# Another tile sequence and ranks by kind for an attention planner

## The chip, the cores and the metric

The kernel runs on the 8 cores of one Trainium2 chip. Each core computes one of the 8 sequences of the batch from end to end, and the cores exchange nothing. The metric is the device time of the slowest core, in microseconds. The engines of a core are TensorE (PE), VectorE (DVE), ScalarE (ACT), GpSimd (POOL) and SyncE (SP), each with its own instruction stream, tied by semaphores.

## The reference, cut to what matters

One layer of an encoder block over T = 2064 rows (16 meta rows and 2048 frames of width 1024):

```
h = h + W_out( sig(gA) * W_a(sparse attention) + sig(gB) * W_b(pooling) )
h = h + HierMoE(rmsnorm(h)),   then a last rmsnorm
attention, for each block of 128 queries:
  score  = sum over 8 heads of relu(iq . ik) * iw          (indexer)
  sel    = the 256 best keys of each query, of those its chunk may see
  logits = q_abs . c * scale, masked outside sel;  p = softmax(logits)
  o      = (p . c) through w_uv
```

A query block sees only keys up to itself, so tile j of 128 queries has 16 + 128(j+1) keys: 144 for tile 0, 2064 for tile 15. Tile 0 has fewer than 256 keys and needs no search.

## The kernel before, in words

The program has stages one after the other: reading and projecting x, attention, the gates (L1302 to L1334), routing, experts, and the last norm. The change touches the attention stage alone. Each stage begins on an engine when the stage before has ended on all of them (`attend_ended`).

The attention works on 16 query tiles in the sequence of `ORDER`; place p of the sequence is tile `ORDER[p]`. For each tile:

- *index* (PE, L1026), *relu* (ACT, L1130), *heads* (PE, L1041) and *scored* (ACT, L1139) make the indexer's scores in chunks of up to 512 keys. The buffer `score3` has three places, so *index* and *scored* of place p wait for *fin* of p-3.
- The *search* finds each query's threshold by 16 halvings. *init* (DVE, L1229) takes the maximum, *start* (POOL, L971 to L974) prepares, then 16 rounds of *count* (DVE, L1236: how many scores lie over the middle, over all of the tile's keys) and *narrow* (POOL, L985 and L989; the last one L985 and L994). *fin* (DVE, L1245 and L1247) writes the mask. Even places form one lane and odd places another; each lane searches one tile at a time, so the rounds of two tiles interleave.
- *query* (PE, L1050), *queried* (ACT, L1146), *absorb* (PE, L1060), *absorbed* and *absq* (ACT, L1153 and L1160), *bound* (PE, L1068), *top* (DVE, L1201) and *shift* (DVE, L1206 and L1210) make the queries and the softmax's bound.
- *logit* (PE, L1080 and L1082), *exp* (ACT, L1169) and *value* (PE, L1099) do the attention, two key blocks of 128 at a time. *logit* waits for *fin* of its tile.
- *copied* (ACT, L1176), *divide* (DVE, L1217), *scale* (POOL, L934), *turn* (PE, L1107), *turned* (DVE, L1224), *project* (PE, L1116 and L1117) and *projected* (ACT, L1181) finish it.
- POOL also builds the diagonal weights (*diag*, L923), and issues DMAs that have to do with later stages: 84 *converts* of expert weights (L953 and L956, 512 KB each), gate weights (L998 and L999) and branch weights w_ba and w_bp (L945). A convert waits for the landing of the one 8 before it. The first branch weight is issued behind *fin* of place 14.

The order of all of this on each engine is fixed when the program is built, by `Plan`: a list scheduler. It holds a queue of steps for each kind, and a cost and a latency for each. At every turn it takes the kinds whose first step can begin, finds the soonest, keeps those of the same engine that can begin within `SLACK` of it, and picks one. The engines then execute in that order, and each waits where its operands are late. The search queues of the lanes are named search0 and search1 (init, count, fin), narrow0 and narrow1.

Of the kernel before, what the change touches and what calls it, by code (L numbers as in the profile page):

```python
# [72 lines left out]
def chunks_of(j):  # L73
    S = 16 + 128 * (j + 1)
    n = (S + 511) // 512
    w = (S + 16 * n - 1) // (16 * n) * 16
    return [(c, min(c + w, S)) for c in range(0, S, w)]


ORDER = [0, 2, 8, 11, 15, 14, 10, 12, 5, 9, 4, 13, 7, 6, 3, 1]  # L80
KEYS = [[16] + list(range(ORDER[p] + 1)) for p in range(NT)]
STEPS = [(p, q, ci) for p in range(NT) for q in range(2) for ci in range(ORDER[p] + 2)]
FIRST_STEP = {p: STEPS.index((p, 0, 0)) for p in range(NT)}
# [57 lines left out]
def score_items(p):  # L141
    return [(ch, c0, c1, pair) for ch, (c0, c1) in enumerate(chunks_of(ORDER[p])) for pair in range(4)]


def searched(p):
    return 16 + 128 * (ORDER[p] + 1) > KTOP


def last_pair(p, q):

    return (FIRST_STEP[p] + (q + 1) * (ORDER[p] + 2) - 1) // 2

# [2 lines left out]
    return (p, 0) if q else (p - 1, 1)  # L155


CONVERT_EVERY = 6000.0


class Plan:

    WIDE, SINGLE = [0, 1], [6]
    LATENCY = {'PE': 320, 'ACT': 145, 'DVE': 170, 'POOL': 125}
    SLACK = 0.0
    FIRST = ('index', 'relu', 'heads', 'scored')
    READER = {'index': 'relu', 'logit': 'exp', 'query': 'queried', 'absorb': 'absq', 'bound': 'top', 'turn': 'turned',
              'project': 'projected'}  # L170

    def __init__(self):
# [10 lines left out]
        for what in ('heads', 'index', 'relu'):  # L183
            q[what] = [(what,) + i for i in items]
        q['scored'] = [('scored', p, ch) for p in tiles for ch in range(len(chunks_of(ORDER[p])))]
        for what in ('query', 'queried', 'absorb', 'absorbed', 'absq', 'bound', 'top', 'copied', 'divide', 'turn', 'turned'):
# [107 lines left out]
    def begin(self, s):  # L294
# [5 lines left out]
        if s[0] == 'convert':  # L300
            t = max(t, CONVERT_EVERY * s[1])
        if homes is None:
# [7 lines left out]
    def run(self):  # L310
        while any(self.queues.values()):
            ready = []
            for kind, queue in self.queues.items():
                got = self.begin(queue[0]) if queue else None
                if got is not None:
                    ready.append((got[0], len(ready), kind, got[1], self.needs(queue[0])[0]))
            soonest = min(ready)
            near = [r for r in ready if r[4] == soonest[4] and r[0] <= soonest[0] + self.SLACK]
            t, _, kind, b, engine = min(near, key=lambda r: (r[2] not in self.FIRST, r[0], r[1]))
            s = self.queues[kind].pop(0)  # L320
            self.clock[engine] = t + self.needs(s)[1]
            self.done[s] = self.clock[engine] + self.LATENCY[engine]
            if b is not None:
                self.place[s], self.after[s] = b, self.users[b]
                self.users[b] = (self.READER[s[0]],) + s[1:]
            self.order.append(s)
        return self
# [1977 lines left out]
```

How the kernel before makes its waits and increments, by code:

```python
    def wait_ge(self, sem, value):  # L42
        if value > self.had.get(sem.name, 0):
            self.engine.wait_ge(sem, value)
            self.had[sem.name] = value
# [561 lines left out]
        def sp_read(sp, w):  # L607
            sp.dma_start(out=ident_f, in_=cid_d).then_inc(d_ident, 16)
            sp.dma_start(out=gbc[0], in_=g1_d.partition_broadcast(128)).then_inc(d_g1, 16)
            for s in PLAN_A:
                if s[0] == 'take':
                    n = s[1]
                    rows = tile_rows(n)[0]
                    src = meta_d if n == 0 else x_d[128 * (n - 1):128 * n, :]
                    w.wait_ge(s_xn, n - 3)
                    sp.dma_start(out=xt4[n % 4][0:rows], in_=src).then_inc(d_xt[n % 4], 16)
                elif s[0] == 'consts':
                    sp.dma_start(out=blockbias, in_=cbb_d).then_inc(d_const, 16)
# [6 lines left out]
        def pool_read(pool, w):  # L625
            pool.memset(ckeys[:, 16, 0:128], 0.0)
            pool.memset(eps_t, EPS).then_inc(s_set, 1)
            pool.dma_start(out=wsmall[:, :, 0:128], in_=win_p[:, :, 512:640]).then_inc(d_wsm, 16)
            pool.dma_start(out=wsmall[:, :, 128:136], in_=win_p[:, :, 928:936]).then_inc(d_wsm, 16)
            pool.dma_start(out=wslab, in_=win_p[:, :, 936:1448]).then_inc(d_wsl, 16)
            w.wait_ge(s_xn, 7)
            pool.dma_start(out=wik[:, :, 0:32], in_=win_p[:, :, 896:928]).then_inc(d_wik, 16)
            pool.dma_start(out=w_iq2, in_=win_p[:, :, 640:896]).then_inc(d_wiq, 16)
```

## Time and profile before

| | |
|---|---|
| runs | 1279.49 us median of 3 (1267.2 to 1285.61) |
| profiled execution | 1270.48 us, span 1268.9 us (core 3, the slowest of 8) |
| spans of the cores | 1248.2 to 1268.9 us |
| busy in the span | PE 76%, DVE 60%, ACT 53%, POOL 40% |

The attention stage of core 3 lies between 132.4 us, its first index matmul, and 635.9 us, the end of the last *projected*. The spans are counted from the first instruction of the core; busy time is that of instructions, and idle time is the rest of a stretch. Line numbers are those of the kernel before; in the changed kernel, all lines behind the class `Plan`'s table are higher by 3 (L1236 there is L1239).

### The profile page before, as it was taken

What the parts mean: (1) busy time and instruction counts of PE and PEld (TensorE: products, weight loads), DVE (VectorE), ACT (ScalarE), POOL (GpSimd) and SP (SyncE); (2) the same over time, 40 slices, a digit from 0 to 9 for tenths busy, and PEclk for the clock granted to TensorE, in tenths of its full rate; (3) what the DMA queues carried; (4) which work ended last, traced back from release to release, by engine and by line L of the source; (5) the groups of instructions that cost most, each with busy time, mean ns of one, the idle gap of its engine ahead of it and who ended that gap; (6) DMA issues with size and microseconds to landing.
All of it is one profiled execution on the core that took longest, in us unless ns stands there. A gap on an engine that the chain in (4) does not pass through costs nothing.

```text
span 1268.9 us, 22953 instructions; the slowest of 8 cores (1248.2 to 1268.9 us)
## 1 busy us (share of the span) xinstructions
PE 968.9 (76%) x7254; PEld 562.0 (44%) x7254; DVE 758.7 (60%) x1255; ACT 669.8 (53%) x1022; POOL 507.2 (40%) x925
## 2 busy tenths in 40 slices
PE   1888778888999889797799999896466978788000
PEld 1554433443545455565544444343355756565000
DVE  2647388999898989876323433357522333233695
ACT  4944777887878988585622222365122533333342
POOL 1128676555566766577511100022034343342122
PEclk9989898999999999898989999998668898888555
DMA  9603487566556566589999450262249999996895
GB/s 195 161 2 40 51 97 100 93 97 101 84 84 93 93 99 92 79 119 120 128 169 114 63 73 1 92 230 111 75 154 322 291 313 306 313 312 234 263 328 219
DMA packets 72141, 187.53 MB, mean 148 GB/s; under 512 B 16696, under 2 KB 28472, under 8 KB 65872
## 3 DMA queue, kind: packets, MB, share of 16 engines
q0 software_dynamic: 49136, 87.35, 41.9%
q1 hardware_dynamic: 18272, 86.05, 21.8%
q10 hardware_dynamic: 4608, 12.58, 2.5%
q8 instruction: 63, 1.03, 0.3%
q14 instruction: 62, 0.51, 0.1%
HBM read 222.93 MB, written 88.08 MB: 245 GB/s over the span
## 4 chain that ended last, share of the span: by engine, by line
PE 49%; DMA 14%; issue 11%; ACT 10%; DVE 8%; POOL 6%; ACTq 0%; POOLq 0%; SPq 0%; DVEq 0%
PE ps L1313 9%; DMA R<-u_rows,R 8%; DMA R<-y_rows 4%; PE ps L1099 4%; PE ps L1787 4%; PE ps L1080 4%; PE ps L1082 4%; ACT R L1130 3%; PE ps L1804 3%; PE ps L1041 3%; PE ps L1665 3%; PE ps L1302 2%; PE ps L1307 2%; PE ps L821 2%; PE ps L1026 2%
## 5 line engine op out<-in xcount | busy, mean ns | idle before, releaser
L1236 DVE TENSOR_SCALAR_CACHE_REDUCE R<-R 128x656 bf16<-128x656 f32 (+14 forms) x240 | 335.5, 1425 | 51.1 <-POOL R L989 47.8
L1169 ACT ACTIVATE R<-ps,R 128x1024 bf16<-128x1024 f32 x152 | 168.1, 1115 | 53.3 <-PE ps L1082 43.1
L1130 ACT ACTIVATE R<-ps 128x800 bf16<-128x800 f32 (+14 forms) x176 | 142.8, 846 | 26.8 <-PE ps L1026 18.7
L1901 DVE COPY R<-ps 128x512 f32<-128x512 f32 x64 | 44.2, 690 | 128.4 <-PE ps L1804 127.5
L1080 PE MATMUL ps<-R 128*128 128x512 bf16 x304 | 117.8, 387 | 2.8 <-ACT R L1169 2.3
L1082 PE MATMUL ps<-R 128*128 128x512 bf16 x304 | 117.6, 387 | 0.0
L985 POOL TENSOR_SCALAR R<-R 128x1 f32<-128x1 f32 x240 | 78.1, 325 | 98.6 <-DVE R L1236 95.5
L1313 PE MATMUL ps<-R 128*128 128x512 bf16 x512 | 116.9, 382 | 0.0
L1787 PE MATMUL ps<-R 128*128 128x192 bf16 x1024 | 105.0, 261 | 8.4 <-issue 7.6
L1787 PEld LDWEIGHTS ps<-R 128*128 128x128 bf16 x1024 | 91.9, 104 | 31.5 <-issue 24.5
L1332 DVE TENSOR_TENSOR R<-R,ps 128x512 f32<-128x512 f32 x64 | 44.0, 688 | 103.5 <-ACT R L1322 71.2
L1041 PE MATMUL ps<-R 128*128 128x400 bf16 (+14 forms) x352 | 90.6, 348 | 19.6 <-ACT R L1130 17.5
L989 POOL TENSOR_SCALAR R<-R 128x1 f32<-128x1 f32 x225 | 86.1, 383 | 39.1 <-POOL R L985 38.0
L1099 PE MATMUL ps<-R 128*128 128x129 bf16 x1216 | 94.5, 223 | 8.0 <-ACT R L1169 6.4
L1099 PEld LDWEIGHTS ps<-R 128*128 128x128 bf16 x1216 | 76.7, 99 | 34.1 <-issue 28.2
L1313 PEld LDWEIGHTS ps<-R 128*128 128x128 bf16 x512 | 50.5, 99 | 61.6 <-issue 2.1
L1720 POOL DMA_INDIRECT y_rows<-R x32 | 31.9, 996 | 108.6 <-DVE R L1901 73.3
L1804 PE MATMUL ps<-R 128*128 128x512 bf16 (+1 forms) x256 | 72.4, 407 | 1.7 <-ACT R L1866 1.6
L1763 PE MATMUL ps<-R 128*128 128x128 bf16 x384 | 36.8, 255 | 45.4 <-DMA R<-u_rows,R 44.1
L1866 ACT COPY R<-ps 128x512 f32<-128x512 f32 x64 | 37.4, 584 | 62.8 <-PE ps L1804 61.1
L1026 PE MATMUL ps<-R 32*128 32x400 bf16 (+14 forms) x352 | 60.3, 349 | 12.5 <-ACT R L1130 6.9
L1843 ACT COPY R<-ps 128x1024 bf16<-128x1024 bf16 x32 | 31.7, 1014 | 65.3 <-PE ps L1763 65.2
(205 smaller groups left out, 1761.7 us busy)
## 6 DMA issues: line engine op xcount, KB each, us to landing
R<-expert_bf SPq DMA_DIRECT2D x32, 1024.0 KB, 10.8
R<-x SPq DMA_DIRECT2D x32, 512.0 KB, 6.0
expert_bf<-w_eg POOLq DMA_DIRECT2D x32, 512.0 KB, 6.2
expert_bf<-w_eu POOLq DMA_DIRECT2D x32, 512.0 KB, 6.4
expert_bf<-w_ed POOLq DMA_DIRECT2D x32, 512.0 KB, 6.4
R<-expert_bf SPq DMA_DIRECT2D x32, 512.0 KB, 11.9
R<-y_rows SPq DMA_DIRECT2D x16, 1024.0 KB, 29.6
out<-R ACTq DMA_DIRECT2D x16, 512.0 KB, 12.1
```

What stands on the lines that cost most here:

```text
L989: pool.tensor_scalar(out=mids[:, n:n + 1], in0=dds[:, n - 1:n], scalar1=Wc[:, n:n + 1], scalar2=mids[:, n - 1:n], op0=ALU.subtract, op1=AL ...
L1026: last = pe.matmul(wide[:, 512 * i:512 * i + c1 - c0], lhsT=iqT_all[32 * a_:32 * a_ + 32, g_, 128 * j:128 * (j + 1)], rhs=ikT[32 * a_:32 * ...
L1041: last = pe.matmul(banks[PSS][:, 0:c1 - c0], lhsT=diag2[p % 2][:, h, :], rhs=rbuf[ITEM_AT[(p, k)] % 2][:, i, 0:c1 - c0], start=(h == 0), s ...
L1080: pe.matmul(o, lhsT=cnT[:, kc0:kc0 + 128], rhs=qabs2[p % 2][:, 4 * q:4 * q + 4, :], start=True, stop=False)
L1082: last = pe.matmul(o, lhsT=mask, rhs=mk_ap(ident_bf, 0, [[pstep(ident_bf), 128], [0, 4], [1, 128]]), start=False, stop=True)
L1099: done = pe.matmul(acc[:, c0:c0 + 129], lhsT=pT[g // 2 % 2][:, h0:h0 + 128], rhs=ckeys[:, KEYS[p][ci], 0:129], start=False, stop=last and ...
L1130: act.activation(out=rbuf[at % 2][:, :, 0:c1 - c0], in_=v3(pairs[plan.place[('index', p, k)]][:, 0:1024], 512)[:, :, 0:c1 - c0], func=AF.R ...
L1169: act.activation(out=pT[n % 2], in_=pairs[plan.place[('logit', n)]][:, 0:1024], func=AF.Exp, scale=ATTN_SCALE, bias=negsh[:, p % 2:p % 2 + ...
L1236: dve.tensor_scalar(out=junk2[p % 2][:, 0:S], in0=score3[p % 3][:, 0:S], scalar1=mids[:, n - 1:n], scalar2=None, op0=ALU.is_ge, op1=ALU.ad ...
L1313: last = pe.matmul(banks[set_ + 2 + i][:, 0:512], lhsT=wt[:, kc, n4 * 128:(n4 + 1) * 128], rhs=uT[:, kc, c0:c0 + 512], start=(kc == 0), st ...
L1787: last = pe.matmul(banks[2 + 2 * (x_ % 2) + i][:, CAP * fh:CAP * (fh + 1)], lhsT=wbuf[x_ % 4][:, c_:c_ + 128], rhs=xTm[x_ % 4][:, kc, :], ...
L1804: last = pe.matmul(banks[6 + hh][lo:hi, 0:512], lhsT=hd[:, f, t0:t1_], rhs=wt[:, c_:c_ + 512], start=(f == 0), stop=(f == 1))
```

## The change

`ORDER` is another permutation of the same 16 tiles. `CONVERT_EVERY` (the spacing that the planner gives to the converts) goes from 6000 to 5700 ns. `SLACK` goes from 0 to 150 ns, and the choice among the steps within it goes by a table of ranks by kind (5 where a kind is not named) in place of one set of kinds that went first. No instruction is added or removed, apart from its order and from how steps are paired where a tile ends in the middle of a wide logit.

```diff
-ORDER = [0, 2, 8, 11, 15, 14, 10, 12, 5, 9, 4, 13, 7, 6, 3, 1]
+ORDER = [0, 1, 2, 11, 4, 10, 7, 8, 9, 13, 5, 15, 12, 14, 6, 3]
...
-CONVERT_EVERY = 6000.0
+CONVERT_EVERY = 5700.0
...
-    SLACK = 0.0
-    FIRST = ('index', 'relu', 'heads', 'scored')
+    SLACK = 150.0
+    RANK = dict(relu=0, heads=0, scored=0, project=0, absq=0, value=0, index=3, projected=3, top=3, narrow1=3,
+                bound=3, narrow0=3, query=3, logit=7, shift=7, absorbed=7, search0=9, scale=9, diag=9, turned=9,
+                absorb=9)
...
-            t, _, kind, b, engine = min(near, key=lambda r: (r[2] not in self.FIRST, r[0], r[1]))
+            t, _, kind, b, engine = min(near, key=lambda r: (self.RANK.get(r[2], 5), r[0], r[1]))
```

Three places show how the order moves. In these rows the last numbers are the size of the output; for a count it is partitions by keys, so 128x400 is tile 2, 128x272 tile 1, 128x528 tile 3, 128x912 tile 6.

**DVE at the start of the attention.** Before, behind the *fin* of tile 0:

```order
L1247 TENSOR_SCALAR R<-R 128x144
L1229 TENSOR_REDUCE R<-R 128x1
L1236 TENSOR_SCALAR R<-R 128x400 x4
L1201 TENSOR_REDUCE R<-ps 128x1
L1236 TENSOR_SCALAR R<-R 128x400 x4
L1229 TENSOR_REDUCE R<-R 128x1
L1201 TENSOR_REDUCE R<-ps 128x1
L1236 TENSOR_SCALAR R<-R 128x400
L1206 TENSOR_TENSOR R<-R 128x1
L1210 TENSOR_SCALAR R<-R 128x1
L1236 TENSOR_SCALAR R<-R 128x1168
```

With the change:

```order
L1250 TENSOR_SCALAR R<-R 128x144
L1232 TENSOR_REDUCE R<-R 128x1
L1204 TENSOR_REDUCE R<-ps 128x1
L1239 TENSOR_SCALAR R<-R 128x272 x2
L1232 TENSOR_REDUCE R<-R 128x1
L1239 TENSOR_SCALAR R<-R 128x272
L1239 TENSOR_SCALAR R<-R 128x400
L1239 TENSOR_SCALAR R<-R 128x272
L1239 TENSOR_SCALAR R<-R 128x400
L1204 TENSOR_REDUCE R<-ps 128x1
L1239 TENSOR_SCALAR R<-R 128x272
```

Tile 2 was searched alone for eight rounds, and then beside tile 8 (1168 keys). Now tiles 1 and 2 are searched side by side, until tile 11 (1552 keys) comes.

**DVE at the end of the attention.** Before, at the *fin* of tile 3 (528 keys):

```order
L1236 TENSOR_SCALAR R<-R 128x528
L1236 TENSOR_SCALAR R<-R 128x272
L1245 TENSOR_SCALAR R<-R 128x16
L1247 TENSOR_SCALAR R<-R 128x528
L1236 TENSOR_SCALAR R<-R 128x272 x2
L1201 TENSOR_REDUCE R<-ps 128x1
L1236 TENSOR_SCALAR R<-R 128x272
```

With the change, at the *fin* of tile 6 (912 keys) and to the last one:

```order
L1250 TENSOR_SCALAR R<-R 128x912
L1204 TENSOR_REDUCE R<-ps 128x1
L1239 TENSOR_SCALAR R<-R 128x528
L1227 COPY R<-ps 128x512
L1220 RECIPROCAL R<-R 128x4
L1239 TENSOR_SCALAR R<-R 128x528 x2
L1204 TENSOR_REDUCE R<-ps 128x1
L1239 TENSOR_SCALAR R<-R 128x528
L1209 TENSOR_TENSOR R<-R 128x1
L1213 TENSOR_SCALAR R<-R 128x1
L1227 COPY R<-ps 128x512
L1220 RECIPROCAL R<-R 128x4
```

Before, 15 counts of tile 1 stand behind the last *fin* of another tile. Now 5 counts of tile 3 do; 11 others of tile 3 stand before it, among 10 of tile 6.

**POOL at the branch weights.** Before:

```order
L945 DMA R<-w_ba 128x4x1024
L985 TENSOR_SCALAR R<-R 128x1
L989 TENSOR_SCALAR R<-R 128x1
L953 DMA expert_bf<-w_eg 128x2048
L945 DMA R<-w_bp 128x4x1024
L985 TENSOR_SCALAR R<-R 128x1
L989 TENSOR_SCALAR R<-R 128x1
```

With the change:

```order
L988 TENSOR_SCALAR R<-R 128x1
L992 TENSOR_SCALAR R<-R 128x1
L956 DMA expert_bf<-w_eu 128x2048
L948 DMA R<-w_ba 128x4x1024
L948 DMA R<-w_bp 128x4x1024
L988 TENSOR_SCALAR R<-R 128x1
L992 TENSOR_SCALAR R<-R 128x1
L937 TENSOR_TENSOR R<-R 128x256
```

Before, 14 *narrow* steps (pairs of L985 with L989 or L994) of tile 1 stand behind w_bp; now 5 of tile 3 do.

## Rows read from the trace of the kernel before

**Rows 1.** The page's first line and the spans of the dies.

```profile
span 1268.9 us, 22953 instructions; the slowest of 8 cores (1248.2 to 1268.9 us)
```

**Rows 2.** Windows of core 3: stretch, length, busy us per engine, granted clock, DMA share, GB/s.

```profile
132.40:160.00 27.60, 22.83 (x193) 12.72 (x194) 7.72 (x22) 22.30 (x40) 17.74 (x41) 0.92 0.52 59
160.00:220.00 60.00, 46.73 (x324) 21.38 (x323) 51.79 (x89) 44.34 (x65) 38.94 (x96) 0.89 0.76 98
220.00:400.00 180.00, 160.85 (x1295) 83.43 (x1293) 170.08 (x205) 146.78 (x182) 103.98 (x243) 0.97 0.58 92
400.00:545.00 145.00, 127.81 (x1106) 73.31 (x1103) 130.34 (x213) 115.46 (x157) 95.40 (x230) 0.96 0.63 92
545.00:590.00 45.00, 41.16 (x397) 26.56 (x397) 32.01 (x77) 33.92 (x45) 33.76 (x82) 0.97 1.00 122
590.00:622.90 32.90, 25.68 (x245) 18.17 (x242) 13.74 (x49) 19.30 (x25) 21.36 (x49) 0.88 1.02 130
622.90:635.90 13.00, 7.17 (x72) 4.51 (x69) 2.05 (x7) 5.69 (x8) 3.92 (x7) 0.98 0.98 109
132.40:635.90 503.50, 432.24 (x3616) 240.06 (x3616) 407.73 (x656) 387.80 (x517) 315.09 (x743) 0.95 0.69 97
635.90:806.00 170.10, 168.75 (x768) 75.79 (x768) 64.78 (x95) 39.41 (x66) 13.41 (x19) 0.98 0.53 77
```

**Rows 3.** Waits of DVE, 132.4 to 636: who for whom, us, times, longest.

```profile
DVE R L1236 <- POOL R L989: 47.8, 66, 3.7
```

**Rows 4.** Timeline of DVE, tile 1's counts alone: start us, length us, idle before.

```profile
613.90 0.50 DVE L1236 TENSOR_SCALAR_CACHE_REDUCE R<-R 128x272 bf16<-128x272 f32 x1 [1.15 <-POOL R L989]
...
615.56 0.50 DVE L1236 TENSOR_SCALAR_CACHE_REDUCE R<-R 128x272 bf16<-128x272 f32 x1 [1.15 <-POOL R L989]
```

**Rows 5.** Groups by shape, stage, counts: busy us, mean ns, idle before.

```profile
L1236 DVE TENSOR_SCALAR_CACHE_REDUCE R<-R 128x656 bf16<-128x656 f32 x16 | 14.3, 891 | 0.4 <-POOL R L989 0.4
L1236 DVE TENSOR_SCALAR_CACHE_REDUCE R<-R 128x400 bf16<-128x400 f32 x16 | 10.0, 627 | 10.0 <-POOL R L989 8.2 <-POOL R L974 1.7
L1236 DVE TENSOR_SCALAR_CACHE_REDUCE R<-R 128x272 bf16<-128x272 f32 x16 | 7.9, 492 | 9.8 <-POOL R L989 9.6 <-POOL R L974 0.2
L1236 DVE DVE_READ_ACCUMULATOR R<-R 128x1 f32 x240 | 19.9, 83 | 0.0
```

**Rows 6.** The same view of DVE from 545 to 584 us.

```profile
L1236 DVE TENSOR_SCALAR_CACHE_REDUCE R<-R 128x912 bf16<-128x912 f32 x12 | 13.9, 1161 | 3.6 <-POOL R L989 3.4
L1236 DVE TENSOR_SCALAR_CACHE_REDUCE R<-R 128x528 bf16<-128x528 f32 x14 | 10.6, 759 | 7.5 <-POOL R L989 7.1 <-POOL R L974 0.3
```

**Rows 7.** Groups of POOL from 132.4 to 160 us.

```profile
L923 POOL TENSOR_TENSOR R<-R 128x256 bf16<-128x256 f32 x15 | 8.8, 610 | 0.0
L989 POOL TENSOR_SCALAR R<-R 128x1 f32<-128x1 f32 x7 | 2.6, 378 | 1.2 <-POOL R L985 1.2
L985 POOL TENSOR_SCALAR R<-R 128x1 f32<-128x1 f32 x7 | 2.1, 303 | 4.1 <-DVE R L1236 4.0
```

**Rows 8.** Timeline of DVE: the first count of the stage.

```profile
146.21 0.63 DVE L1236 TENSOR_SCALAR_CACHE_REDUCE R<-R 128x400 bf16<-128x400 f32 x1 [1.71 <-POOL R L974]
```

**Rows 9.** Timeline of POOL and PE: w_bp's issue, and the gates' first matmuls.

```profile
592.83 0.81 POOL L945 DMA_DIRECT2D R<-w_bp  x1
636.38 1.87 PE L1302 MATMUL ps<-R 128*128 128x512 bf16 x4 [1.14 <-ACT R L1181]
638.04 1.91 PE L1307 MATMUL ps<-R 128*128 128x512 bf16 x4
```

**Rows 10.** DMA issues of short windows, KB, us to landing: at 592, 440 and 610 us.

```profile
R<-w_bp POOLq DMA_DIRECT2D x1, 1024.0 KB, 26.6
...
expert_bf<-w_ed POOLq DMA_DIRECT2D x1, 512.0 KB, 6.0
...
expert_bf<-w_eg POOLq DMA_DIRECT2D x1, 512.0 KB, 24.6
```

**Rows 11.** DMA issue of the whole page: the longest landing among large loads of POOL.

```profile
R<-w_out POOLq DMA_DIRECT2D x1, 2048.0 KB, 30.9
```

## The prediction

> **What bounds the kernel now.** I began with the page and its span [rows 1], and then cut core 3's span into windows by stage, since the change can only move the attention stage (132.4 to 635.9 us, 503.5 us). Behind it, the gates keep PE busy for 168.75 of 170.1 us [rows 2]: they start when attention ends, and neither their work nor that of later stages changes. So the question is the length of the attention stage.
>
> Over the stage DVE is busy 407.73 us, ACT 387.80, PE 432.24 and POOL 315.09 [rows 2]. PE's number flatters it: its matmuls overlap and their ends are modelled. Reading DVE by stretches tells more [rows 2]. From 220 to 400 us it is busy 170.08 of 180 us: there DVE is the end of everything. Outside this stretch it idles: 19.9 us up to 160, 8.2 up to 220, 9.9 up to 400, 14.7 up to 545, 13.0 up to 590, 19.2 up to 622.9 (the *fin* of the last tile) and 10.9 in the last 13 us, 95.8 us in all. The waits of DVE say why: 47.8 us of them are counts that wait for POOL's *narrow* [rows 3]. A tile alone in its lane pays 1.15 us of idle DVE for each round [rows 4]; beside a long tile that gap is filled by the other lane's count.
>
> The stage is therefore DVE's work, which is the same for any sequence of tiles, plus DVE's idle time. I price the idle time of the new order by stretches, from rows of this trace.
>
> **The front (first 87.6 us, idle 28.1 now).** Before, the first count comes at 146.2 us [rows 8], 13.8 us into the stage, and then tile 2 runs eight rounds alone. In the new order tile 1 comes second. Its scores need one chunk of 272 keys in place of 400, so I take the first count 11 us in, 9.5 of them idle. Then tiles 1 and 2 run 16 rounds side by side. DVE's part of a round is 0.49 + 0.63 for the counts, 2 x 0.08 for the accumulator reads [rows 5] and some 0.25 of other steps: 1.54 us. A lane's own trip is 0.63 + 1.15 = 1.78 us. POOL's part is two narrows of 0.30 + 0.17 + 0.38 us, the 0.17 being the gap of 1.2 us over 7 times, so 1.70, and one other piece of about 0.61 (diag, scale or a convert) [rows 7]: 2.3 us. POOL decides here, and DVE idles 0.76 us in each of 16 rounds, 12 us. The remaining 40 us go at the rate of 160 to 220 (8.2 of 60): 5.4. Sum 27, against 28.1. The bounds are 23 (no other piece, each round 2.0 us) and 38 (two more pieces per round, 3.0 us).
>
> **The tail (43.1 us idle now, from 545).** This is where the order changes most. Before, tile 6 is searched beside tile 3, and then tile 1 alone for 15 rounds: 32.9 us of which DVE works 13.7 [rows 2], an idle 1.28 us per round. Now tile 3 runs 11 rounds beside tile 6 and 5 alone. The pair of the same widths is in the trace: from 545 to 584, 12 counts of 912 keys and 14 of 528 had 3.6 + 7.5 = 11.1 us of idle before them [rows 6], 0.93 per round. So 11 x 0.93 = 10.2, 5 x 1.28 = 6.4, and the last stretch from *fin* to the end, 10.9 now, becomes 13, since tile 3 has five key blocks where tile 1 has three (4 more steps, two exps of about 1.1 us). Sum 29.6, a gain of 13.5. Bounds 26 (the last stretch unchanged, solo rounds at the bare 1.15) and 33 (the backlog of tile 14's logits lengthens the end by three more exps).
>
> **The middle.** DVE's busy time there is 407.7 less the front's (87.6 - 27 = 60.6) and the tail's: 11 rounds of 39/12 - 0.93 = 2.32, 5 of 13.74/15 + 0.27 = 1.19, and 2.4 at the end, 33.9. That leaves 313 us, where 300.4 stand now with 24.6 idle. In the new middle every pair has at least one tile of 1040 keys or more, as from 220 to 400, where idle is 9.92 per 170.08 busy; I take that rate, 18.3 us, and add 2.9 for tile 4 (656 keys) beside tile 11: its count of 0.89 + 0.08 leaves 0.18 of the 1.15 open in 16 rounds [rows 4, 5]. Sum 21.2. The bounds are 16 (the ranks feed the lanes better than before) and 35 (the rate of 400 to 545, 14.66 per 130.34).
>
> **The sum.** 27 + 21.2 + 29.6 = 77.8 us of idle in place of 95.8: attention ends 18 us earlier. With all three upper bounds it is 106, 10 us later than now; with all lower ones 65, 31 earlier.
>
> **POOL's DMAs.** Spacing converts at 5.7 us in place of 6 adds none. Their 0.6 us issues stay on POOL between narrows; in the middle, where POOL is busy 104 of 180 us [rows 2], that is covered by its own slack; without that slack it would cost up to 0.6 us a convert. The branch weights do move. w_bp is issued at 592.8 and lands 26.6 us later [rows 9, 10], at 619.4; L1307, its first reader, starts at 638.0, so 18.6 us of cover. Now 5 narrows follow w_bp in place of 14: 5 x (0.84 + 1.28) + 15 = about 26 us to the end of attention, and 2 more to its reader. Cover shrinks to about 1.5 us. I charge 1 us for it; bounds 0 and 7 (a landing like that of w_out, 30.9, and some queue [rows 11]). PE is queued behind this wait, and with it the gates. The Trainium skill ("DMA: Bandwidth & Descriptors", Anatomy of one DMA) fits a GpSimd DMA as 2.0 us plus the bytes over 436 GB/s. By that estimate w_bp's 2 MB would land in about 7 us and the charge would be 0; the measured 26.6 us differs by far, with the DMA engines fully used at that time, and the measurement decides.
>
> Net gain: 18 - 1 = 17 us. The profiled execution took 1270.5 us, so it would take 1253.5. That execution lies 9 us under the median of the three runs and 5.2 under the mean of all four. I add 6.5 for the level of a median: **1260 us**.
>
> **The rivals.**
> 1. *POOL bounds the front and the middle stays ragged.* Rounds of tiles 1 and 2 take 3.0 us (front idle 38), the middle runs halfway to the poorer rate (28). For it: a new pair of short tiles has no filler, and POOL was already busy 17.7 of 27.6 us at the start [rows 2]. Against: POOL idled 4.0 us before L985 there [rows 7]. Idle is then 96, gain 0 less 1: about 1276 us; halfway cases 1268. Chance 0.17.
> 2. *The gates wait for w_bp.* Landing 33 us instead of 26.6 costs 6: 1266 us. For it: converts' landings rose from 6.0 to 24.6 us in the tail [rows 10]. Against: w_ba and w_bp now have no convert between them. Chance 0.08.
> 3. *The ranks feed DVE better than any row shows.* Middle idle 12 to 16, front 23: the gain is 26 to 30, about 1249 us. For it: waits on PE and ACT within the middle are short ones that another choice can remove. Chance 0.14.
> 4. *Slower: converts outrun the DMA engines and block POOL.* The place is the tail's convert, which waits for the landing of the one 8 before it, 8 x 5.7 = 45.6 us earlier. From 545 on the DMA share is 1.00 [rows 2]. Once landings exceed 45.6 us, POOL stands, and all narrows behind it, by the excess at each convert. To turn 17 us of gain into a loss of 10, the excesses of the last six converts must sum to 27, landings of 50 us. For it: the share and the rise to 24.6 [rows 10]. Against: that is half of the point where it decides. Time 1287 us. Chance 0.03.
> 5. *PE's clock.* Now the granted clock falls from 0.96 to 0.88 as DVE's solo rounds thin out PE's work from 590 [rows 2]. It is one of two levels at any instant, 2.4 or 1.2 GHz, so 0.88 is about a quarter of the stretch at 1.2. In a denser tail it could stay at 2.4, which I price within the forecast: at most 3 us. The Trainium skill ("TensorE: Matmul & The Clock Gate", What's actually happening) says that the throttled state is the default and that activity releases it; by it those 3 us would come, and the trace agrees in the direction of the change (0.97 while PE is busy 41.2 of 45 us, 0.88 at 25.7 of 32.9).
>
> **How the numbers follow.** The forecast (gain 8 to 24) has 0.58, and the rivals 0.17, 0.08, 0.14 and 0.03. The cases of a smaller gain reach to 1277, and rival 3 to 1245; the range 1245 to 1277 leaves out the slower case, the worst of rival 1 and the best of rival 3, with the spread of a median of a few runs (half a per cent) counted in. About 2% (25.6 us, a time under 1254 or over 1305) is what a measurement of this kernel can tell from no change. Rival 3 gives most of its 0.14 to faster, and the upper edge of the forecast some 0.08 more: 0.20 faster. Slower by 2% needs rival 4 at its full size: 0.02. The rest, 0.78, is within 2%.
>
> **What would show it.** Right: in the profile of the changed kernel the stage from the first L1029 to the last L1184 lasts 485 to 488 us; DVE idles about 27 us in its first 88; the last *fin* comes about 15 us before its end; the waits of counts for POOL fall from 47.8 us to about 40; the gates start within 2 us of the end of attention, and last 170 us as now. Wrong: a front with over 35 us of idle DVE (rival 1), a PE wait for w_bp before L1310 (rival 2), idle POOL before converts in the tail (rival 4), or DVE idle under 16 us in the middle (rival 3). If the stage shortens as said and the time does not, a later stage took it back, which I do not expect.

## The result: 1.5% faster, 1255 us against 1277

The changed kernel takes 1254.98 us (median of 4 runs, 1250.37 to 1258.96), the kernel before, beside it, 1276.99 us (median of 4). The ratio is 0.985, with a 95% interval of 0.981 to 0.990. The interval lies wholly under 1, and the gain is less than 2%. The forecast was 1260 us, in a range of 1245 to 1277. The profiled execution took 1254.57 us against 1270.48, 15.9 us less; the prediction's sum said 17 less. Some executions of these kernels run some per cent longer, at a lower granted clock of TensorE: every ratio here is taken without them, while the medians of the experiments are over all executions.

The page of the changed kernel begins with the span; below it the busy tenths of DVE and the granted clock of PE in 40 slices of 31 us each, and the group of all *counts* (busy us, mean ns of one | idle before them and what ended it).

```profile
span 1253.0 us, 22954 instructions; the slowest of 8 cores (1230.0 to 1253.0 us)
...
DVE  3557467889999999988333333356632323224695
...
PEclk9999876789999999999999999998669889889555
...
L1239 DVE TENSOR_SCALAR_CACHE_REDUCE R<-R 128x272 bf16<-128x272 f32 (+13 forms) x240 | 335.3, 1425 | 33.9 <-POOL R L992 31.1
```

The attention stage lies in the fifth to the twentieth slice: DVE stands at 9 from the tenth to the seventeenth, and climbs to that from 4 over the front. The windows of core 3 by stretch of the attention stage show the same in numbers (columns as in [rows 2]: stretch, length, busy us of PE, PEld, DVE, ACT, POOL, granted clock, DMA share, GB/s). The stage begins at 135.3 and ends at 627.1 us.

```profile
135.30:162.90 27.60, 23.44 (x190) 13.59 (x191) 10.71 (x35) 21.89 (x39) 20.23 (x51) 0.87 0.44 72
162.90:222.90 60.00, 47.23 (x275) 19.48 (x272) 43.56 (x91) 36.93 (x55) 45.52 (x112) 0.70 0.69 91
222.90:402.90 180.00, 158.98 (x1286) 83.87 (x1287) 166.96 (x254) 145.34 (x198) 120.14 (x286) 0.94 0.64 96
402.90:564.00 161.10, 150.50 (x1330) 85.50 (x1329) 151.46 (x193) 137.00 (x174) 94.89 (x215) 1.00 0.70 101
564.00:598.00 34.00, 33.17 (x334) 21.86 (x331) 27.96 (x63) 27.75 (x34) 25.54 (x62) 1.00 1.04 116
598.00:611.00 13.00, 9.82 (x97) 6.62 (x97) 5.39 (x16) 8.69 (x11) 6.40 (x15) 1.00 1.02 133
611.00:627.10 16.10, 11.29 (x114) 7.43 (x111) 2.28 (x8) 9.41 (x12) 3.54 (x6) 0.93 0.79 130
135.30:627.10 491.80, 434.42 (x3616) 238.34 (x3616) 408.32 (x656) 387.01 (x517) 316.26 (x744) 0.93 0.70 99
627.10:797.00 169.90, 167.89 (x768) 75.57 (x768) 65.40 (x95) 39.45 (x65) 13.46 (x19) 0.99 0.47 75
```

The work of DVE is the same (408.3 us against 407.7 in [rows 2]), so what the stage lost it lost in idle time: 83.5 us in place of 95.8. Taking the third column of busy times from the lengths, the idle time is 16.9 + 16.4 in the front, 13.0 + 9.6 in the middle, 6.0 + 7.6 + 13.8 in the tail.

| idle DVE, core 3, us | before | predicted | after |
|---|---|---|---|
| front, the first 87.6 us | 28.1 | 27 | 33.3 |
| middle | 24.6 | 21.2 | 22.7 |
| tail, from 545 us before and 564 us after | 43.1 | 29.6 | 27.5 |
| sum | 95.8 | 77.8 | 83.5 |

The waits of DVE in the stage (who for whom: us, times, longest) show what went: the counts waited 47.8 us for POOL's *narrow* [rows 3], and now wait 31.1. Nearly all of that went in the tail, as the last two rows show: the first is the tail before (545 to 635.9 us), the second the tail now (564 to 627.1).

```profile
DVE R L1239 <- POOL R L992: 31.1, 59, 2.1
DVE R L1227 <- PE ps L1110: 11.8, 8, 3.1
DVE R L1232 <- ACT R L1142: 10.8, 3, 6.0
...
DVE R L1236 <- POOL R L989: 20.5, 24, 3.7
...
DVE R L1239 <- POOL R L992: 4.5, 7, 1.2
```

Core 3's attention is 11.7 us shorter. Over the eight cores of the two profiled executions the mean of the stage went from 504.5 to 490.3 us, 14.2 less; the gates took 171.4 and 170.3, routing 125.3 in both, and the experts 234.0 and 229.5. The experts' share needs a repetition, which the first two runs below are.

### The profile page after: what moved, and what is told of

It reads as the page before. It is cut to its first block, busy times and chain, and to the rows that moved or that the text cites. A ratio compares the mean times of both kernels' runs of the same rounds, so it can differ in the third digit from the quotient of the medians.

```text
span 1253.0 us, 22954 instructions; the slowest of 8 cores (1230.0 to 1253.0 us)
## 1 busy us (share of the span) xinstructions
PE 970.5 (77%) x7254; PEld 558.1 (45%) x7254; DVE 759.3 (61%) x1255; ACT 669.6 (53%) x1022; POOL 508.1 (41%) x925
## 4 chain that ended last, share of the span: by engine, by line
PE 53%; issue 11%; DMA 11%; ACT 9%; DVE 8%; POOL 5%; another core or an unknown queue 1%; SPq 1%; ACTq 0%; POOLq 0%; DVEq 0%
PE ps L1316 9%; PE ps L1790 5%; DMA R<-u_rows,R 5%; PE ps L1102 5%; PE ps L1083 4%; PE ps L1085 4%; PE ps L1044 4%; ACT R L1133 3%; PE ps L1807 3%; DMA R<-y_rows 3%; PE ps L1668 3%; DMA R<-x 3%; PE ps L1305 2%; PE ps L1310 2%; PE ps L1029 2%
## 5 line engine op out<-in xcount | busy, mean ns | idle before, releaser
L1239 DVE TENSOR_SCALAR_CACHE_REDUCE R<-R 128x272 bf16<-128x272 f32 (+13 forms) x240 | 335.3, 1425 | 33.9 <-POOL R L992 31.1
L1133 ACT ACTIVATE R<-ps 128x800 bf16<-128x800 f32 (+14 forms) x176 | 144.1, 845 | 29.1 <-PE ps L1029 19.4
L1083 PE MATMUL ps<-R 128*128 128x512 bf16 x304 | 115.8, 381 | 1.2 <-DVE R L1250 0.4
L1316 PE MATMUL ps<-R 128*128 128x512 bf16 x512 | 116.1, 380 | 0.0
L1085 PE MATMUL ps<-R 128*128 128x512 bf16 x304 | 115.6, 380 | 0.0
L1044 PE MATMUL ps<-R 128*128 128x400 bf16 (+14 forms) x352 | 97.8, 368 | 18.7 <-ACT R L1133 13.1
L1325 ACT ACTIVATE R<-ps 128x512 f32<-128x512 f32 x32 | 19.1, 598 | 88.5 <-PE ps L1316 88.5
L1715 POOL DMA_INDIRECT R<-u_rows,R x48 | 49.4, 1028 | 39.5 <-DVE R L1621 24.8
## 6 DMA issues: line engine op xcount, KB each, us to landing
R<-y_rows SPq DMA_DIRECT2D x16, 1024.0 KB, 26.2
```

Of the source, the lines that this page charges most:

```text
L1044: last = pe.matmul(banks[PSS][:, 0:c1 - c0], lhsT=diag2[p % 2][:, h, :], rhs=rbuf[ITEM_AT[(p, k)] % 2][:, i, 0:c1 - c0], start=(h == 0), s ...
L1083: pe.matmul(o, lhsT=cnT[:, kc0:kc0 + 128], rhs=qabs2[p % 2][:, 4 * q:4 * q + 4, :], start=True, stop=False)
L1085: last = pe.matmul(o, lhsT=mask, rhs=mk_ap(ident_bf, 0, [[pstep(ident_bf), 128], [0, 4], [1, 128]]), start=False, stop=True)
L1133: act.activation(out=rbuf[at % 2][:, :, 0:c1 - c0], in_=v3(pairs[plan.place[('index', p, k)]][:, 0:1024], 512)[:, :, 0:c1 - c0], func=AF.R ...
L1239: dve.tensor_scalar(out=junk2[p % 2][:, 0:S], in0=score3[p % 3][:, 0:S], scalar1=mids[:, n - 1:n], scalar2=None, op0=ALU.is_ge, op1=ALU.ad ...
L1316: last = pe.matmul(banks[set_ + 2 + i][:, 0:512], lhsT=wt[:, kc, n4 * 128:(n4 + 1) * 128], rhs=uT[:, kc, c0:c0 + 512], start=(kc == 0), st ...
```

## The experiments

Each mean of a stage below is that of the eight cores in the profiled execution. Each ratio is to the kernel before, timed beside the experiment. The edits are shown against the changed kernel, except where the text says otherwise.

### Both kernels once more

Two copies, unchanged; the first is the kernel before, the second the changed one.

> The kernel before once more, for its stages. Of the 15.9 us between the two profiled executions, core 3's attention stage gave 11.7, and the mean over the cores was 14.2; the experts' stage was 4.5 us shorter in the mean (234.0 to 229.5) though its code is the same. Theory A (the experts' stage varies from execution to execution): here its mean over the cores is anywhere from 228 to 236 us, and attention is 504 us as before, within 2. Theory B (the change shortens the experts' stage): its mean is 233 to 235 here, and 229 to 230 in the changed kernel again.

> The changed kernel once more, timed. Attention 490 us in the mean over the cores, within 2. Theory A: the experts' stage differs from 229.5 by some us either way. Theory B: 229 to 230 again. Ratio to the kernel before 0.983 to 0.988.

Before: 1269.34 us in this one execution, attention 503.9, experts 233.9. Changed: 1258.08 us, ratio 0.987 (0.983 to 0.992), attention 489.6, experts 234.2. The attention stage repeats within 0.7 us in both kernels, 14.3 us apart here. The experts' stage does not: 229.5 in the first profile of the changed kernel, 234.2 in the second. So what repeats is a shorter attention stage; the 4.5 us of the experts in the first comparison are within what that stage varies by.

### The tile sequence alone

The edit is against the kernel before, which keeps its spacing of 6000 and its rule.

```diff
-ORDER = [0, 2, 8, 11, 15, 14, 10, 12, 5, 9, 4, 13, 7, 6, 3, 1]
+ORDER = [0, 1, 2, 11, 4, 10, 7, 8, 9, 13, 5, 15, 12, 14, 6, 3]
```

> The new tile sequence alone, with SLACK 0, the old set of kinds that go first, and converts at 6000 ns. Theory 1 (the gain is that of DVE's idle time at the ends, which the sequence sets, as the prediction had it): attention 10 to 14 us shorter than before, ratio about 0.99, DVE idle after the last fin of a long tile as in the changed kernel. Theory 2 (sequence and ranks only work together: with the old rule ACT and PE spend the first 100 us on other steps than the scores, so that a search waits for its tile): no gain or a loss, attention 505 to 520 us, with more DVE idle in the middle.

1308.21 us, ratio 1.025 (1.016 to 1.034): slower than the kernel before. The attention stage takes 533.9 us, 29 more than before and 14 more than the worst that was expected. Windows of its core 3, the front, the next 200 us, the middle (up to the last count of tile 14, as 564 us in the changed kernel) and the tail's rounds, the stretch from the last *fin* to the end, and the stage:

```profile
132.90:220.50 87.60, 70.45 (x435) 31.36 (x436) 46.87 (x116) 55.78 (x88) 58.35 (x145) 0.69 0.61 79
220.50:420.50 200.00, 165.88 (x1267) 86.51 (x1265) 167.31 (x257) 140.35 (x190) 122.59 (x291) 0.85 0.56 88
220.50:602.30 381.80, 327.59 (x2612) 176.30 (x2610) 331.19 (x463) 283.83 (x372) 222.46 (x524) 0.90 0.62 92
602.30:645.80 43.50, 40.59 (x399) 26.41 (x397) 27.55 (x68) 34.44 (x42) 27.13 (x65) 1.00 0.98 129
645.80:668.50 22.70, 17.32 (x176) 11.90 (x174) 3.31 (x12) 15.03 (x18) 5.89 (x10) 0.94 0.34 52
132.90:668.50 535.60, 455.94 (x3616) 245.97 (x3616) 408.92 (x656) 389.07 (x517) 313.83 (x743) 0.88 0.64 91
```

DVE works as long as ever and idles 126.7 us: 40.7 in the front, 32.7 in the next 200 us, where the changed kernel loses 13 in 180, and 19.4 behind the last *fin*. The middle idles 50.6 us in all, and the tail 16.0 + 19.4 = 35.3, still under the 43.1 of the kernel before. A sequence with the shortest tiles first and last is thus not what gains; planned by the old rule and spacing, it loses.

### The ranks alone

```diff
-ORDER = [0, 1, 2, 11, 4, 10, 7, 8, 9, 13, 5, 15, 12, 14, 6, 3]
+ORDER = [0, 2, 8, 11, 15, 14, 10, 12, 5, 9, 4, 13, 7, 6, 3, 1]
-CONVERT_EVERY = 5700.0
+CONVERT_EVERY = 6000.0
```

> SLACK 150 and the ranks alone, with the old tile sequence and converts at 6000 ns. Theory 1: the ends stay as they were (15 counts of a short tile alone behind the last fin of another), so the gain is 0 to 5 us. Theory 2: no gain or a loss of up to 8 us, as the old sequence was fitted to the old rule. Theory 3 (the ranks are what feeds DVE): attention 10 us or more shorter.

1291.32 us, ratio 1.013 (1.009 to 1.017), attention 523.2. Windows of core 3, the front, the stretch before the last *fin*, the end, and the stage:

```profile
127.90:215.50 87.60, 70.53 (x482) 33.35 (x482) 57.23 (x105) 64.76 (x100) 55.03 (x133) 0.84 0.53 83
...
560.30:624.40 64.10, 53.68 (x545) 35.02 (x543) 40.83 (x116) 44.44 (x58) 49.32 (x118) 1.00 0.97 122
624.40:645.30 20.90, 10.61 (x90) 6.88 (x88) 3.47 (x12) 7.62 (x11) 5.03 (x9) 0.80 0.93 126
127.90:645.30 517.40, 437.17 (x3616) 239.34 (x3616) 408.32 (x656) 387.43 (x517) 316.75 (x743) 0.93 0.63 94
```

Idle DVE is 109.1 us on this core. Its front is like the old one's (30.4), the last two stretches idle 40.7 us. So the rule, like the sequence, loses alone, and by more than the 8 us that were expected at worst. Whether the two gain together is the next experiment.

### The old spacing under the new plan

```diff
-CONVERT_EVERY = 5700.0
+CONVERT_EVERY = 6000.0
```

> The changed kernel with converts at 6000 ns, so new sequence and new ranks together. Theory 2 (sequence and ranks work together, the spacing is a shift of the fit): most of the gain stays, attention 490 to 503 us, ratio 0.985 to 1.0. Theory 1 of the ends: 490 us, as the spacing touches no DVE step. A theory that the spacing matters by itself would need 504 us or more.

1276.98 us, ratio 1.000 (0.996 to 1.003): the whole gain is gone, with 0.3 us of spacing, where most of it was expected to stay. So sequence and rule together gain nothing either; it takes all three. The attention stage, at 504.6 us, is back where it was: no core takes under 501.8 us for it, and none over 494.6 in the two profiles of the changed kernel. The new spacing with the old sequence and rule was not run. The spacing does two things: it places the converts, and, as they occupy POOL in the planner's reckoning, it changes every choice behind them. The last two experiments part these.

### Tile 1 at the end again

```diff
-ORDER = [0, 1, 2, 11, 4, 10, 7, 8, 9, 13, 5, 15, 12, 14, 6, 3]
+ORDER = [0, 2, 11, 4, 10, 7, 8, 9, 13, 5, 15, 12, 14, 6, 3, 1]
```

> The changed kernel with tile 1 moved from second to last place, the rest of the sequence, ranks and spacing as they are. By the prediction's sum of idle time: the front gains some 6 us (33.3 us of DVE idle in the changed kernel's first 88, 28.1 before), and the tail pays 5 solo rounds more and a later end, 8 to 13 us; attention 492 to 500 us. Theory F (the front with two short tiles costs most): below 488. Theory T (short tiles last alone make a ragged tail): above 500.

1268.61 us, ratio 0.993 (0.991 to 0.996), attention 499.0: within the 492 to 500 that the idle-time sum gave. The front and the last two stretches of core 3:

```profile
133.30:220.90 87.60, 66.31 (x496) 35.69 (x496) 57.80 (x110) 58.81 (x93) 58.50 (x140) 0.81 0.56 91
...
606.20:617.90 11.70, 9.52 (x88) 5.72 (x84) 4.90 (x18) 9.28 (x12) 8.34 (x19) 1.00 1.05 140
617.90:634.00 16.10, 10.29 (x110) 7.45 (x110) 3.58 (x12) 8.16 (x12) 4.71 (x8) 0.90 0.58 99
```

With tile 1 back at the end the front idles 29.8 us, 3.5 less than in the changed kernel, where 6 less were expected. So tile 1 in the second place costs the front, and the stage as a whole is 8.7 us shorter with it. How much of the 8.7 us is tile 1's place, and how much the other order that the planner then gives to all steps, this run does not part; the last experiment shows that the order alone can move the stage by more.

### PE kept busy in the front

In the front the granted clock is low: 0.70 from 162.9 to 222.9 us, and 0.89 in the same stretch before [rows 2]. Here each *index* step of places 3 to 5 issues two more full-height matmuls, whose result nobody reads.

```diff
+                    if p in (3, 4, 5):
+                        for i in range(2):
+                            pe.matmul(wide[:, 512 * i:512 * i + c1 - c0], lhsT=cmaxB, rhs=cnT[:, c0:c1],
+                                      start=True, stop=True)
```

> The changed kernel with two extra matmuls of full height ahead of each index step of places 3 to 5 (tiles 11, 4 and 10, 36 steps), written over at once; the order of all else is the same. In the changed kernel the granted clock is 0.57 and 0.75 in the 80 us from 175 on, and DVE idles 33.3 us in the first 88 where the prediction had 27. Theory C (the low clock costs this: the scores of tile 11 are late): the extra work lifts the clock in that stretch to over 0.9, DVE idle there falls by 3 to 7 us, and attention is 0 to 6 us shorter in spite of 72 matmuls more. Theory D (the clock is only a sign of a PE that waits, and costs nothing): attention as before or up to 10 us longer by the extra matmuls of 0.2 to 0.4 us each, DVE idle the same or more.

1267.1 us, ratio 0.992 (0.989 to 0.994), attention 490.3, the same as without. The 40 us of lowest clock, first in the changed kernel, then here, both core 3, and the whole front here:

```profile
175.30:215.30 40.00, 32.83 (x150) 11.37 (x150) 27.96 (x53) 23.57 (x33) 29.78 (x71) 0.57 0.84 106
```

```profile
172.90:212.90 40.00, 31.21 (x197) 13.44 (x195) 28.08 (x57) 23.47 (x35) 29.49 (x71) 0.91 0.87 105
...
132.90:220.50 87.60, 74.04 (x530) 37.13 (x530) 51.65 (x123) 58.66 (x91) 63.67 (x156) 0.91 0.62 83
```

The clock rose from 0.57 to 0.91 and DVE's busy time in the stretch from 27.96 to 28.08 us; over the whole front DVE idles 35.9 us, 2.6 more than without. That does not acquit the slow PE, since the extra matmuls spend what the clock gives. In the stretch 40 of them are busy 10.8 us, and PE as a whole stays as busy as before (31.2 us against 32.8). So the run shows that a higher clock bought with extra work gains nothing. What it would gain without that work is open.

On three cores of this run the gates waited for w_bp, longest on core 1. The waits of PE there, 610 to 650 us:

```profile
PE ps L1309 <- DMA R<-w_bp: 5.8, 1, 5.8
```

Why this version's ratio is above that of the changed kernel is not settled. The experts took 240.2 us in its profile, more than in any other, and the gap before the gates was 1.5 us in the mean (0.6 in the changed kernel); neither was varied by itself.

### Converts out of the front

The first five converts are issued ahead of the stage, and left out where the plan has them.

```diff
+            for i in range(5):
+                convert(pool, w, i)
...
-                    convert(pool, w, s[1])
+                    if s[1] >= 5:
+                        convert(pool, w, s[1])
```

> The changed kernel with its first five converts issued by POOL just before the attention stage, where POOL waits for the projections to end, in place of among the narrows of tiles 1 and 2; all else in the same order. Theory P (POOL decides the side-by-side rounds of tiles 1 and 2, 2.3 us each as the prediction had it): POOL is relieved of up to 4 x 0.6 us, and those 16 rounds end 1 to 2.4 us earlier; attention up to 2 us shorter if the tile behind them is ready. Theory Q (something else decides, the scores of the next tile above all): attention the same within 1 us.

1261.33 us, ratio 0.987 (0.984 to 0.990), attention 490.2. Front of core 3:

```profile
133.90:221.50 87.60, 70.59 (x494) 33.90 (x495) 56.17 (x131) 60.03 (x96) 62.20 (x157) 0.79 0.71 84
```

Idle DVE is 31.4 us against 33.3, and the stage is no shorter. The converts' time on POOL is at most 2 us of the front's miss.

### The spacing alone, the order kept

The plan is made with 5700 and then only the converts are put where a spacing of 6000 has them.

```diff
-        PLAN_B = plan.order
+        PLAN_B = [s for s in plan.order if s[0] != 'convert']
+        for i in range(N_CONV_FIRST):
+            at = [n for n, s in enumerate(PLAN_B) if plan.needs(s)[0] == 'POOL' and s[0] != 'convert'
+                  and plan.done[s] >= 6000.0 * i + 125 + plan.needs(s)[1]]
+            PLAN_B.insert(at[0] if at else len(PLAN_B), ('convert', i))
```

> The changed kernel's order of all steps except the converts, planned with 5700 ns; the 84 converts alone are put later among POOL's steps, at a spacing of 6000 ns. The changed kernel planned with 6000 ns ran 14 us longer in the attention stage (504.6 against 490.3). Theory S (the spacing itself costs, by POOL's time where converts stand or by later DMAs that meet the branch weights): attention 497 to 505 us. Theory R (the spacing costs nothing, the loss came because the planner then puts all other steps in another order): 489 to 493 us.

1260.2 us, ratio 0.990 (0.987 to 0.993), attention 490.9: the gain of the stage stays. But on four of the eight cores the gates started 2.4 to 9.0 us after attention. On core 0, the waits of PE from 600 to 660 us, and w_ba and w_bp at their issue with the time from issue to landing:

```profile
PE ps L1309 <- DMA R<-w_bp: 9.6, 1, 9.6
```

```profile
L952 POOL DMA_DIRECT2D R<-w_ba x1: 814/814/814, 596.7 to 596.7; - x1
L952 POOL DMA_DIRECT2D R<-w_bp x1: 780/780/780, 597.5 to 597.5; - x1
...
DMA to landing us min/median/max: 25.7/30.6/35.6
```

w_bp took 35.6 us to land here, and PE stood 9.6 us for it. Behind its issue, five converts go out before attention ends on this core; in the changed kernel, on core 3, one does. That these later converts slow it is likely and not shown: the other four cores have the same order, and w_bp lands there in 22.1 to 24.5 us.

### The order of the other spacing

The reverse: planned with 6000, the converts then placed at 5700.

```diff
-CONVERT_EVERY = 5700.0
+CONVERT_EVERY = 6000.0
...
+                  and plan.done[s] >= 5700.0 * i + 125 + plan.needs(s)[1]]
```

> The reverse: all steps except the converts in the order that the planner gives with 6000 ns, the converts alone at a spacing of 5700 ns. Theory S: attention 490 to 496 us. Theory R: 502 to 507 us, as with 6000 ns, ratio to the kernel before 0.995 to 1.003.

Only two executions can be compared, 1279.91 and 1271.65 us, so there is no ratio. The attention stage of the profile is 509.3 us, 19 longer than in the changed kernel, whose sequence, ranks and convert spacing it shares. The middle, the tail's rounds, the end and the whole stage of core 3:

```profile
223.20:577.00 353.80, 314.34 (x2565) 170.06 (x2566) 318.44 (x447) 278.78 (x367) 214.42 (x505) 0.93 0.64 96
577.00:623.70 46.70, 43.72 (x445) 29.23 (x443) 30.96 (x76) 36.23 (x42) 29.47 (x71) 1.00 1.03 129
623.70:646.20 22.50, 15.54 (x150) 10.23 (x148) 3.42 (x11) 13.62 (x18) 4.71 (x8) 0.91 0.32 61
135.60:646.20 510.60, 444.94 (x3616) 242.97 (x3616) 407.08 (x656) 387.11 (x517) 313.61 (x743) 0.90 0.65 96
```

Behind the last *fin* it takes 22.5 us against 16.1, with 19.1 of idle DVE against 13.8; its front idles as much as the changed kernel's (33.3). The middle idles 35.4 us against 22.7, and the tail's rounds 15.7 against 13.6. With the experiment before, this settles what the spacing does to the attention stage: it is the order of the other steps that moved with it, not the converts' own times. Which steps of that order matter no run shows.

## Why the prediction was right, and where it was not

**What bounds the kernel.** That the stage is a fixed work of DVE plus its idle time held in every kernel: on core 3 DVE's busy time was 406.6 to 408.9 us in all of them, while the stage went from 488 to 536. The gain lies where it was looked for, in the tail. The gates start 0.4 us after attention and last 169.9 us.

**The front: the step that failed.** The term said 27 us and the trace shows 33.3; no other term is so far off. The windows part it: up to the first *index* of tile 4 (182.8 us, 1.4 behind the end of tile 1's *fin*), then to the start of tile 4's search, then to the end of the 87.6 us.

```profile
135.30:182.90 47.60, 37.39 (x315) 22.36 (x316) 24.42 (x78) 33.50 (x58) 36.02 (x93) 0.86 0.46 67
182.90:196.00 13.10, 11.27 (x45) 2.88 (x46) 8.94 (x17) 8.48 (x13) 10.44 (x24) 0.50 1.01 113
196.00:222.90 26.90, 22.00 (x106) 7.82 (x104) 20.91 (x33) 16.84 (x23) 19.29 (x46) 0.69 0.70 102
```

The first part was near: 47.6 us with 23.2 idle, where 11 us and 16 rounds of 2.3 were said (47.8 us), with 21.7 idle. Part of that is luck: the first count comes 12.9 us into the stage and not 11, and the rounds take 2.0 us and not 2.3. The remaining 40 us idle 4.2 + 6.0 = 10.2 us where the rate of 160 to 220 gave 5.4. That was the wrong row. The timeline there, of DVE and of PE's first *index* for tile 4 (start, length, what, idle before it and who ended it):

```profile
181.11 0.36 DVE L1250 TENSOR_SCALAR R<-R 128x272 bf16<-128x272 f32 x1
...
182.81 0.74 PE L1029 MATMUL ps<-R 32*128 32x336 bf16 x4
...
191.06 1.83 DVE L1239 TENSOR_SCALAR_CACHE_REDUCE R<-R 128x1552 bf16<-128x1552 f32 x1 [0.76 <-POOL R L992]
...
195.47 0.84 DVE L1232 TENSOR_REDUCE R<-R 128x1 f32<-128x656 f32 x1 [2.58 <-ACT R L1142]
...
199.55 1.83 DVE L1239 TENSOR_SCALAR_CACHE_REDUCE R<-R 128x1552 bf16<-128x1552 f32 x1 [0.68 <-POOL R L992]
```

Tile 2 is through at 190, and tile 11 (1552 keys) is alone until the *init* of tile 4 (656 keys) at 195.5, which comes late by its scores: 0.76 + 2.58 = 3.3 us. Beside tile 4, tile 11 still waits 0.68 us in a round, where 0.18 had been worked out, and later ones less (3.5 us in 13 rounds). The score buffer has three places, and place 4 may not be filled before *fin* of place 1, which is tile 1. That *fin* ends at 181.5, the first *index* of tile 4 starts at 182.8, and its scores take until 195.4. That this is why tile 4 is late is read from the timeline and the code, and no run took it away. These scores are made at a granted clock of 0.50, and whether a faster PE would have them ready in time is open: with the extra matmuls in each *index* step and a clock of 0.91 they took as long (184.3 to 197.0). What the runs do show is that the converts on POOL are worth no more than 2 us, and that with tile 1 at the end the front gets 3.5 us back. Rival 1's place was right, the front, but not its mechanism, rounds of 3.0 us.

**The middle.** 22.7 us against 21.2. The rate of 220 to 400, plus the charge for tile 4, came out here; in the two kernels below with the same sequence it did not.

**The tail.** 27.5 against 29.6, by errors that cancel in part. Cut at the *fin* of tile 6 (595), DVE idles 5.2 us in the 11 rounds of tile 3 beside tile 6, 0.47 each where [rows 6] gave 0.93, and 8.4 us in the 5 alone, 1.7 each where 1.28 was said. Behind the last *fin* it idles 13.8 against 13.

```profile
564.00:595.00 31.00, 30.58 (x314) 20.44 (x311) 25.79 (x59) 25.91 (x32) 22.56 (x58) 1.00 1.03 117
595.00:611.00 16.00, 12.41 (x120) 8.03 (x118) 7.57 (x21) 10.53 (x13) 9.38 (x19) 1.00 1.02 128
```

The idle time of the rounds alone is also not of the kind that was priced. Half of it is one wait of *top* for PE's *bound*, which stands between two counts in DVE's order:

```profile
605.73 0.69 DVE L1204 TENSOR_REDUCE R<-ps 128x1 f32<-128x512 f32 x1 [4.15 <-PE ps L1071]
```

The last *fin* comes 16.1 us before the end; about 15 was said.

**The stage's length.** 485 to 488 us was said and core 3 took 491.8. That the profiled times differ by 15.9, so near to the 17 of the sum, is partly luck: attention gave 11.7 on core 3, and the experts, which vary by that much between executions, 4.1. By the means of two profiles each, attention gave 14.3. The medians lie 22.0 us apart, which the sum did not say either.

**w_bp.** PE waits for it on no core in the two profiles of the changed kernel, so the charge of 1 us was not needed. On core 3 w_bp landed at 623.3:

```profile
L948 POOL DMA_DIRECT2D R<-w_bp x1: 775/775/775, 597.1 to 597.1; - x1
...
DMA to landing us min/median/max: 21.7/23.9/26.2
```

```profile
627.55 1.87 PE L1305 MATMUL ps<-R 128*128 128x512 bf16 x4 [1.14 <-ACT R L1184]
```

The cover is 4.2 us to the first matmul of the gates. Over the eight cores it is 1.3 to 8.5 us, and 0.5 to 6.0 in the repetition, where the kernel before had 11.8 to 21.6. The prediction named L1307 as the first reader; the program waits for both branch weights ahead of that first matmul, so core 3's cover before was 17 us and not 18.6. Rival 2 is real all the same: in three of the experiments (extra matmuls, early converts, re-spaced converts) some cores waited, up to 5.8, 2.7 and 9.6 us. By the fit in the Trainium skill ("DMA: Bandwidth & Descriptors", Anatomy of one DMA), this transfer would be an estimated 7 us for the 2 MB that it reads (the 1024 KB of [rows 10] are what it writes). The traces have 26.2, and 35.6 in the re-spaced kernel, so with the DMA engines fully used they disagree with it, and a cover is to be measured against the larger.

**The rivals.** 3 (the ranks feed DVE better) fell: the middle idled 22.7 us, not 12 to 16, and the ranks with the old sequence cost 19 us. 4 (converts block POOL) did not come: no convert from 540 us to the end of the stage has more than 0.11 us of idle POOL before it on core 3, they land within 24.6 us, and the counts' waits for POOL fell, further than the 40 us that were said. 5: the clock stayed at 1.00 from 564 us to the last *fin* and was 0.93 behind it. The Trainium skill ("TensorE: Matmul & The Clock Gate", What's actually happening) has activity release the throttle. In the tail the trace agrees in direction: before the last *fin* PE is busy 43.0 of 47 us at 1.00, where it was 66.8 of 77.9 at 0.97 and 0.88. In the front it does not, if busy time is taken for activity: 0.57 at 32.8 of 40 us. What the clock was worth in the tail no run parts from the rest.

**What the sum could not see.** It prices a sequence of tiles by how long each runs beside which other. For the two experiments with the planner at 6000 it gives the same 78 us as for the changed kernel; the last one idles 103.5 (510.60 less 407.08). The difference is in the order of steps within the same sequence. Idle DVE of core 3, us, in kernels that share the new sequence:

| | front | middle | tail |
|---|---|---|---|
| before, for comparison | 28.1 | 24.6 | 43.1 |
| changed | 33.3 | 22.7 | 27.5 |
| order of the other spacing | 33.3 | 35.4 | 34.8 |
| sequence alone, old rule | 40.7 | 50.6 | 35.3 |

In all three the tail idles some 8 us less than before, or more: that part of the gain goes with the sequence. The rest of the tail and the middle hang on the order of steps, and a poor order costs more than the tail saves. The prediction put the new spacing at nothing (it "adds none"), and it decided this. The sum was right for the changed kernel because that kernel's middle came out as smooth as the stretch taken for it, and nothing in the prediction showed that it would: that much was luck. Rival 1 had a ragged middle, at 0.17; the chance of one, with the gain gone, should have been well above that.

## What to carry to other kernels

Where one engine works the same total in every schedule, price a re-ordering by that engine's idle time, stretch by stretch, each with a row of its own; and for a tile that comes early, ask which earlier tile's end frees its buffer. A planner's constants act jointly: 0.3 us of spacing took the whole gain here, and two of the change's three parts were slower than before without the others, so a part is not judged alone, and a range for such a change has to allow for all of the gain. When a stage is shortened, measure how long the prefetch for the next one takes under load on every core, not on one.

## What the hardware showed that was not expected

- For 40 us the granted clock of PE was 0.57, that is mostly at the lower of its two levels, while its records fill 32.8 of the 40 us; with 47 more matmuls in the same stretch it was 0.91 and they fill 31.2. The busy share of PE did not tell which clock it had.
- One and the same load, w_bp, took 22.2 to 31.6 us on the eight cores of the kernel before, 19.4 to 26.6 on those of the changed kernel, and 22.1 to 35.6 on those of the kernel with re-spaced converts, which has the same DMAs in another spacing.
- The experts' stage, whose work is the same in all kernels here, took 229.5 to 240.2 us in the mean of eight cores from one execution to another.
